# Attention loads in the order of use on two queues, and a feed-forward that takes its normalisation factor late

## The diff under test

In the attention, `pick`, `mask` and `q` are loaded on ScalarE's queue. On SyncE's queue head 0 comes ahead of the gates of group 1, the gates of group 2 ahead of all that concerns the cache, and the first cache loads are issued within the loop; the cache products begin at step 10 instead of 2. The products of the output gate (`gr`) move behind the first `peak`, and their sigmoid lies in the cache ring instead of `pexp`. In the feed-forward the matmuls take `x2 * g2` without the factor of the token; `inv` is multiplied in behind the gate product (`zz`) and behind the down product (`yd`), and not to the up product, whose factor comes in after the down product. Squares are added on VectorE and only two matmuls a norm remain. VectorE makes all low parts of the weights; GpSimd makes none. A `Sqrt` is called ahead of the end, and the stores of the result go by two queues. The diff, cut to its core:

```diff
@@ -764,8 +764,10 @@
 QUERIES_AT = {tick_at(2 * g - 5) + 6: g for g in range(2, NGROUP)}
 GATES_AT = {max(0, tick_at(2 * g - 5) - 4): g for g in range(2, NGROUP)}
 VALUES_AT = {tick_at(2 * g - 2) + 2: g for g in range(2, NGROUP)}
-SCORES_AT = {2 + 2 * c: c for c in range(NCC + 1)}
-SEXP_AT = 3 + 2 * NCC
+SCORES0 = 10
+SCORES_AT = {SCORES0 + 2 * c: c for c in range(NCC + 1)}
+CACHE_AT = {2 + 2 * i: i for i in range(CRING)}
+SEXP_AT = SCORES0 + 1 + 2 * NCC
 STURN_AT = {SEXP_AT + 1 + i: i for i in range(NCC + 1)}
 SVALUE_AT = {SEXP_AT + 2 + NCC + i: i for i in range(NCC + 1)}
 FOX_LAST = NSLOT + TIMES_LAG + 1
@@ -979,33 +981,32 @@
...
             load_gates(0)
+            load_head(0)
             load_gates(1)
-            load_head(0)
-            sp.dma_start(pick[:], d["pick"]).then_inc(c_in, 16)
-            sp.dma_start(q[:], d["gqT"].rearrange("(g p) t -> p g t", p=P)).then_inc(c_in, 16)
-            sp.dma_start(mask[:], d["gla_mask"]).then_inc(c_in, 16)
-            load_head(1)
-            load_head_values(0)
-            sp.wait_ge(filled, 6)
-            for h in range(HEADS):
-                k, e = divmod(h, 2)
-                sp.dma_start(qblk[e * HD:(e + 1) * HD, k, e * ON:(e + 1) * ON], d["qT"][h * HD:(h + 1) * HD, OP:OWN]).then_inc(qs_in, 16)
-            sp.wait_ge(filled, 13)
-            for k in range(HEADS // 2):
-                sp.dma_start(s[QPAD * k:QPAD * k + 2 * ON, 1:PAST], d["cache_f"][2 * ON * k:2 * ON * (k + 1), 0:PAST - 1]).then_inc(f_in, 16)
-            for i in range(2):
-                load_cache(i)
             load_values(0)
             sp.dma_start(st[:, 0], d["state"]).then_inc(st_in, 16)
+            load_head(1)
+            load_gates(2)
+            load_head_values(0)
             load_values(1)
-            sp.dma_start(kn[:], d["new_kT"][:, SEQ:NTOK].rearrange("(k p) t -> p k t", p=P)).then_inc(n_in, 16)
-            load_head_values(1)
-            load_cache(2)
-            i = CRING
             for step in range(NSTEP):
                 if step % NFC == 1 and 2 <= step // NFC + 1 < HEADS:
                     load_head(step // NFC + 1)
-                if step in GATES_AT:
+                if step == 1:
+                    sp.wait_ge(filled, 13)
+                    for h in range(HEADS):
+                        k, e = divmod(h, 2)
+                        sp.dma_start(qblk[e * HD:(e + 1) * HD, k, e * ON:(e + 1) * ON], d["qT"][h * HD:(h + 1) * HD, OP:OWN]).then_inc(qs_in, 16)
+                    for k in range(HEADS // 2):
+                        sp.dma_start(s[QPAD * k:QPAD * k + 2 * ON, 1:PAST], d["cache_f"][2 * ON * k:2 * ON * (k + 1), 0:PAST - 1]).then_inc(f_in, 16)
+                    sp.dma_start(kn[:], d["new_kT"][:, SEQ:NTOK].rearrange("(k p) t -> p k t", p=P)).then_inc(n_in, 16)
+                if step in CACHE_AT:
+                    if step == 2:
+                        sp.wait_ge(gate, 1 + GH)
+                    load_cache(CACHE_AT[step])
+                if step == 5:
+                    load_head_values(1)
+                if step in GATES_AT and GATES_AT[step] > 2:
...
+            act.dma_start(pick[:], d["pick"]).then_inc(c_in, 16)
+            act.dma_start(mask[:], d["gla_mask"]).then_inc(c_in, 16)
+            act.dma_start(q[:], d["gqT"].rearrange("(g p) t -> p g t", p=P)).then_inc(c_in, 16)
...
-            act.activation(pexp[:, 0, 0:GH * OWN].rearrange("p (h t) -> p h t", h=GH), gr[:], ACT.Sigmoid).then_inc(sig, 1)
+            act.activation(cache[:, 0, 0:GH * OWN].rearrange("p (h t) -> p h t", h=GH), gr[:], ACT.Sigmoid).then_inc(sig, 1)
...
-                if n == 0:
-                    dve.wait_ge(gate, 1 + GH)
...
+                if step == 0:
+                    dve.wait_ge(sig, 1)
+                    dve.tensor_scalar(gn[:], gn[:], GK ** -0.5, None, ALU.mult).then_inc(gate, 1)
+                    dve.wait_ge(gate, 1)
+                    for h in range(GH):
+                        dve.scalar_tensor_tensor(out=gr[:, h], in0=gr[:, h], scalar=gn[:, h:h + 1], in1=cache[:, 0, h * OWN:(h + 1) * OWN],
+                                                 op0=ALU.mult, op1=ALU.mult).then_inc(gate, 1)
...
-            for t in range(0, NTILE, 2):
-                subtract_high(pool, t).then_inc(w_lo_even, 1)
...
+            act.wait_ge(c_in, 32)
             for t in range(KD):
                 high_w(t + SPLIT)
+                act.wait_ge(added, t + 1)
+                act.activation(h2[:, HI, t], x2[:, t], ACT.Copy, scale=g2[:, t:t + 1]).then_inc(h_hi, 1)
                 square(t)
             root(0)
-            for k in range(KD):
-                act.wait_ge(scaled, k + 1)
-                act.activation(h2[:, HI, k], sq[:, k], ACT.Copy).then_inc(h_hi, 1)
             for n in range(NF):
-                act.wait_ge(tile_done, gate_tile(n) + 1)
+                act.wait_ge(z_made, n + 1)
                 if n >= 2:
                     act.wait_ge(silu, n - 1)
-                act.activation(sg[:, n % 2], bank(gate_tile(n)), ACT.Sigmoid).then_inc(sig, 1)
-                high_w(gate_tile(n) + SPLIT)
+                act.activation(sg[:, n % 2], zz[:, n % 2], ACT.Sigmoid).then_inc(sig, 1)
                 if n:
                     act.wait_ge(a_made, n)
                     act.activation(a2[:, HI, n - 1], act_in[:, (n - 1) % 2], ACT.Copy).then_inc(a_hi, 1)
+                high_w(gate_tile(n) + SPLIT)
                 high_w(gate_tile(n) + 1 + SPLIT)
...
+            act.activation(warm[:], eps[:], ACT.Sqrt)
...
+            for k in range(1, KD, 2):
+                act.wait_ge(y_scaled, k + 1)
+                act.dma_start(d["yT"][k * P:(k + 1) * P, :], y[:, k]).then_inc(y_stored, 16)
...
+                if t < NTILE:
+                    k = depth(t)
+                    dve.wait_ge(w_hi, t + 1)
+                    dve.tensor_tensor(wsp[:, t % SPLIT, LO, 0:k], wraw[:, t % RAW, 0:k], wsp[:, t % SPLIT, HI, 0:k].bitcast(F32),
+                                      ALU.subtract).then_inc(w_lo, 1)
+
+            def sum_squares(i, k):
+
+                dve.wait_ge(squared, KD * i + k + 1)
+                if k > 1:
+                    dve.wait_ge(sq_sum, (KD - 2) * i + k - 1)
+                dve.tensor_tensor(sq[:, 0], sq[:, 0], sq[:, k], ALU.add).then_inc(sq_sum, 1)
+
+            def low_h(k):
+                dve.wait_ge(h_hi, k + 1)
+                dve.scalar_tensor_tensor(out=h2[:, LO, k], in0=x2[:, k], scalar=g2[:, k:k + 1], in1=h2[:, HI, k].bitcast(F32),
+                                         op0=ALU.mult, op1=ALU.subtract).then_inc(h_lo, 1)
...
+            low_w(0)
             for k in range(KD):
                 dve.wait_ge(m_hi, k + 1)
                 dve.tensor_tensor(m2[:, LO, k], mraw[:, k], m2[:, HI, k].bitcast(F32), ALU.subtract).then_inc(m_lo, 1)
-            for t in range(SPLIT):
+            for t in range(1, SPLIT):
                 low_w(t)
             dve.wait_ge(x_in, 16)
+            dve.wait_ge(c_in, 32)
             for t in range(KD):
                 low_w(t + SPLIT)
                 dve.wait_ge(tile_done, t + 1)
                 dve.tensor_tensor(x2[:, t], bank(t), x2[:, t], ALU.add).then_inc(added, 1)
-            dve.wait_ge(c_in, 32)
-            invert(0)
-            for k in range(KD):
-                scale(k, 0, x2, g2, sq).then_inc(scaled, 1)
-                if k:
-                    dve.wait_ge(h_hi, k)
-                    dve.tensor_tensor(h2[:, LO, k - 1], sq[:, k - 1], h2[:, HI, k - 1].bitcast(F32), ALU.subtract).then_inc(h_lo, 1)
-            dve.wait_ge(h_hi, KD)
-            dve.tensor_tensor(h2[:, LO, KD - 1], sq[:, KD - 1], h2[:, HI, KD - 1].bitcast(F32), ALU.subtract).then_inc(h_lo, 1)
+                if t:
+                    low_h(t - 1)
+                if t > 1:
+                    sum_squares(0, t - 1)
+            low_h(KD - 1)
             for n in range(NF):
-                dve.wait_ge(sig, n + 1)
-                dve.tensor_tensor(sg[:, n % 2], bank(gate_tile(n)), sg[:, n % 2], ALU.mult).then_inc(silu, 1)
+                dve.wait_ge(tile_done, gate_tile(n) + 1)
+                if n == 0:
+                    invert(0)
+                dve.tensor_tensor(zz[:, n % 2], bank(gate_tile(n)), inv[:, 0], ALU.mult).then_inc(z_made, 1)
                 if n:
                     low_a(n - 1)
+                dve.wait_ge(sig, n + 1)
+                dve.wait_ge(z_made, n + 1)
+                dve.tensor_tensor(zz[:, n % 2], zz[:, n % 2], sg[:, n % 2], ALU.mult).then_inc(silu, 1)
+                low_w(gate_tile(n) + SPLIT)
+                dve.wait_ge(silu, n + 1)
+                dve.wait_ge(tile_done, gate_tile(n) + 2)
+                dve.tensor_tensor(act_in[:, n % 2], bank(gate_tile(n) + 1), zz[:, n % 2], ALU.mult).then_inc(a_made, 1)
                 low_w(gate_tile(n) + 1 + SPLIT)
-                dve.wait_ge(tile_done, gate_tile(n) + 2)
-                dve.wait_ge(silu, n + 1)
```

(69 more changed lines are left out.)

## What the kernel has to compute

```python
def _rmsnorm(x, g):
    y = x * lax.rsqrt(jnp.mean(jnp.square(x), axis=-1, keepdims=True) + EPS)
    return y * g
# layer: x += concat(fox, gla)(_project(_rmsnorm(x))) @ w_out
# fox: softmax(q.k/sqrt(d) + c[t] - c[s]) @ v, causal; new tokens: 4096 cached rows and themselves
# gla: S_t = diag(alpha_t) S_(t-1) + k_t^T v_t,  o_t = q_t S_t, then norm and gate silu(gr)
def _swiglu(h, w_gate, w_up, w_down):
    return (jax.nn.silu(h @ w_gate) * (h @ w_up)) @ w_down
# x += _swiglu(_rmsnorm(x)); y = _rmsnorm(x)
```

## The kernel as it stood

| | us |
|---|---|
| median of 3 runs (1056.35 to 1062.33) | 1060.13 |
| the profiled execution | 1055.69 |
| span of its slowest core | 1054.1 |
| PE busy (81%) | 852.3 |
| DVE busy (46%) | 485.7 |
| ACT busy (35%) | 367.1 |
| POOL busy (23%) | 245.2 |

### Profiler output for the unedited kernel

One profiled execution on the slowest core, in us unless ns is written; L12 is line 12 of the kernel. 1 busy time (PEld: TensorE's weight loads), 2 busy tenths in 40 slices (PEclk: granted clock), 3 DMA queues, 4 the chain that ended last, 5 costly groups with the idle time before them and its releaser, 6 DMA issues. The chain is left out here.

```text
span 1054.1 us, 16311 instructions; the slowest of 8 cores (1038.6 to 1054.1 us)
## 1 busy us (share of the span) xinstructions
PE 852.3 (81%) x5563; PEld 689.0 (65%) x5563; DVE 485.7 (46%) x815; ACT 367.1 (35%) x643; POOL 245.2 (23%) x118
## 2 busy tenths in 40 slices
PE   0699999899999999980248868877764799999995
PEld 0597687678767867870014445554544699999994
DVE  2841363561454137101748745456323367777322
ACT  2432221430341134111115455454533354445331
POOL 2460011110030012012413322222003234444430
PEclk9999999999999999995559888898886999999998
DMA  8203134311422362419897654790018435556611
GB/s 277 93 6 121 47 120 150 92 60 51 160 71 72 123 167 85 147 43 199 164 282 199 202 118 109 214 226 21 29 32 282 158 104 181 186 180 228 192 53 41
DMA packets 62031, 139.29 MB, mean 132 GB/s; under 512 B 11872, under 2 KB 30576, under 8 KB 57040
## 3 DMA queue, kind: packets, MB, share of 16 engines
q1 hardware_dynamic: 59488, 127.59, 41.4%
q10 hardware_dynamic: 2464, 10.66, 3.1%
HBM read 108.88 MB, written 29.35 MB: 131 GB/s over the span
## 5 line engine op out<-in xcount | busy, mean ns | idle before, releaser
L1938 PE MATMUL ps_ffn<-h,wsp_n 128*128 128x260 f32 x1056 | 130.3, 287 | 4.3 <-DVE h L1885 4.2
L1938 PEld LDWEIGHTS ps_ffn<-h,wsp_n 128*128 128x128 f32 x1056 | 129.8, 191 | 5.4 <-issue 5.2
L1764 POOL TENSOR_TENSOR wsp_n<-wraw_n,wsp_n 128x1024 fp32r<-128x1024 f32 (+1 forms) x34 | 90.8, 2672 | 141.9 <-ACT wsp_n L1806 141.9
L697 PE MATMUL ps_project<-h_high,w_high 128*128 128x512 f32 (+2 forms) x320 | 118.6, 371 | 2.0 <-POOL h_low L385 2.0
L697 PE MATMUL ps_project<-h_high,w_low 128*128 128x512 f32 (+2 forms) x320 | 117.1, 366 | 0.0
L697 PE MATMUL ps_project<-h_low,w_high 128*128 128x512 f32 (+2 forms) x320 | 116.7, 365 | 0.0
L385 POOL TENSOR_TENSOR h_low<-x_raw,h_high 128x2048 fp32r<-128x2048 f32 (+2 forms) x10 | 42.5, 4249 | 296.1 <-ACT h_high L425 296.1
L697 PE MATMUL ps_project<-w_high,h_high 128*128 128x512 f32 (+1 forms) x272 | 107.2, 394 | 0.0
L697 PE MATMUL ps_project<-w_low,h_high 128*128 128x512 f32 (+1 forms) x272 | 106.2, 390 | 0.0
L697 PE MATMUL ps_project<-w_high,h_low 128*128 128x512 f32 (+1 forms) x272 | 106.1, 390 | 0.0
L1066 POOL TENSOR_TENSOR kx<-kx,kr 128x1024 f32<-128x1024 f32 (+1 forms) x27 | 59.7, 2214 | 188.4 <-ACT kx L1119 188.4
(11 more groups left out here) (203 smaller groups left out, 1356.5 us busy)
## 6 DMA issues: line engine op xcount, KB each, us to landing
w_raw<-in_w_in SPq DMA_DIRECT2D x24, 512.0 KB, 13.0
wraw_n<-in_w_gate SPq DMA_DIRECT2D x22, 512.0 KB, 3.3
wraw_n<-in_w_up SPq DMA_DIRECT2D x22, 512.0 KB, 4.4
wraw_n<-in_w_down SPq DMA_DIRECT2D x16, 704.0 KB, 5.1
x_raw<-in_x_all ACTq DMA_DIRECT2D x8, 1024.0 KB, 8.9
cache<-in_cache_k SPq DMA_DIRECT2D x8, 1024.0 KB, 12.9
cache<-in_cache_v SPq DMA_DIRECT2D x8, 1024.0 KB, 8.0
out_new_kT<-stage SPq DMA_DIRECT2D x16, 256.0 KB, 3.0
```

The costliest lines, as they stand in the source:

```text
L697: last = pe.matmul(out, lhs, rhs, start=k == 0 and m == 0, stop=k == KD - 1 and m == 2)
L1764: return e.tensor_tensor(wsp[:, t % SPLIT, LO, 0:k], wraw[:, t % RAW, 0:k], wsp[:, t % SPLIT, HI, 0:k].bitcast(F32), ALU.subtract)
L1938: last = pe.matmul(bank(t), wsp[:, t % SPLIT, w, k], rhs, start=i == 0 and k == 0 and m == 0, stop=(kind != "down" or i == 1) and k == dep ...
```

## Expected

Loads were taken to set the pace at the attention's start, not TensorE (81% busy). Attention 17, gate passage 10, sums of squares 3, end 1, minus 1 for low parts gave 30 us: 1060 to 1030, range 1016 to 1044.

## Timing with the edit

Faster: a run takes 2.3% less time than it did.

The kernel after takes 1035.82 us (median of 4 runs), beside 1060.84 us for the kernel before (median of 4 runs). The ratio is 0.9765 with a 95% interval of 0.9736 to 0.9794, that is 25 us or 2.4% faster. The forecast was 1030 us with a range of 1016 to 1044, so the time lies inside it and 6 us above its middle.

The account below looks back on a forecast made before the run.

Parts of the forecast that it names:

- The attention, forecast 17 us: Attention's start: step 3 begins at about 522 instead of 542, 20 us, of which 17 counted as cache work falls into fuller steps.
- Group 2's gates ahead of the cache: Load queue at the attention's start: with these gates issued before the cache, step 3 starts 20 us earlier.
- The cache's work begun eight steps later: Attention: cache work falls into fuller steps, so only 17 of the 20 us at the start were counted.
- The cost of fuller steps, 3 us: Attention: the deduction for cache work falling into fuller steps, from 20 us down to 17.
- First scores, forecast 9 us earlier: Attention's start: VectorE's first scores, at 518.98 before, come about 9 us earlier with mask, pick and queries on the other queue.
- its worst case, of 1070 us: Whole kernel: VectorE's loop does not fit and attention gives its start back to cache loads; about 1070 us; slower: 0.03.
- The passage to the gate tiles, forecast 10 us (from 12.5): Feed-forward, output tiles to gate tiles: with the factor out, the first gate tile follows at once; 12.5 us less, 10 counted.
- VectorE makes all low parts, forecast 1 us lost: Feed-forward pairs: VectorE's loop of about 5.6 us nearly fits TensorE's 5.8 us; 1 us taken as cost.
- a loop of 7.3 us a pair: Feed-forward, part of the slower case: VectorE's loop does not fit, costing 33 us over 22 pairs; slower: 0.03.
- Sums of squares and the end, forecast 3 and 1 us: Down tiles: one or two of eight 0.44 us sums remain, saving 3 us; warmed table and second store queue save 1.

## Afterwards

### Why the prediction was right in the sum and wrong in its parts

The kernel went from 1060.84 to 1035.82 us. The main cause is at the start of the attention: the gates of the second group of gated linear attention (group 2) land early, and no cache work stands ahead of them in program order any more, so that this group starts 20.8 us earlier; with the attention's edits alone the kernel took 1045.21 us, 15.1 us less than the 1060.30 us beside it. The feed-forward's edits alone took off 9.4 us (1048.35 beside 1057.75).

- **The attention, forecast 17 us.** It measured 15.1 us. The start of group 2 was forecast 20 us earlier and came 20.8 us earlier (65.3 to 44.5 us into the attention). The size was right, the account of it was not.
- **Group 2's gates ahead of the cache, taken as what carries the 20 us.** This step of the prediction failed. That load moved alone, in the kernel before, brought group 2's start forward by 8.4 us and took 5 us off (1055.36 beside 1060.30). The whole new order of loads with the cache's products left at step 2 brings no more: group 2 starts 58.6 us into the attention, 6.7 us earlier than before, and the time stands at a ratio of 0.9861 to the kernel before, where the feed-forward alone has 0.9909.
- **The cache's work begun eight steps later, booked only as a cost of 3 us.** Its gain was put at nothing, and it is the largest single part measured. With the cache products put back to step 2 in the kernel after, group 2 started 14.1 us later and the time rose to 1046.67 us beside a before of 1060.30, a ratio of 0.9861 instead of 0.9765, so about 10 us went. VectorE's rows stand in the order of its program, and at step 1 it then waits 7.09 us for the log gates of the cache, with group 2's gates behind it. That the gates' place and the delay together gave the forecast 20 us is luck: the forecast had the one alone give them. No run has the delay without the new order of loads, so whether it would bring its 10 us by itself is open.
- **The cost of fuller steps, 3 us.** It is real. From the scores of step 28 to those of step 30 the kernel after takes 13.4 us, where the kernel before and the one with the cache products at step 2 take 8.2 and 8.1 us: the exponential of the cache (3.72 us on ScalarE) and a lower granted clock of TensorE (0.50 for some 10 us on core 4) come there. At step 20, which the exponential has left, 3 us come back (11.4 instead of 14.3 us). That leaves some 2 us of cost.
- **First scores, forecast 9 us earlier.** They came 4.2 us earlier (42.6 to 38.4), though the first use of the picks came 16.4 us earlier. By the rows there are two reasons; no run put either to the test. One is that `gr` and `gn` on ScalarE's queue end a wait of 21.0 us of ScalarE and `later` one of 10.56 us of VectorE. The other is that the output gate's products, which left this path, had cost 6 us beside GpSimd's work: a `TENSOR_SCALAR` of 4 elements a partition took 2.32 us there, and 0.17 us in its new place, where GpSimd is idle. In the kernel after the delay has passed to the operations that now run beside GpSimd: four products of 128x32 take 4.86 us instead of 0.50.
- **What the sum did not have: the give-back at head 2.** The forecast spoke of a start given back to cache loads only in its worst case, of 1070 us. From step 6 to step 11 the lead over the kernel before fell from 22.0 to 13.5 us, since head 2 is still issued behind 4 MB of cache and values. With head 2 ahead of them the kernel stood 7.8 us further on at the last scores, and took 1027.28 us beside 1057.75, a ratio of 0.9716, which is 5 us less than the kernel after by the ratios.
- **The passage to the gate tiles, forecast 10 us (from 12.5).** It brought about 5: from the end of the attention to the first `act_in` went from 67.6 to 62.2 us. The late factor itself did its work (6.5 us from the last output tile to the first `act_in`). But the sum took seven output tiles at TensorE's 2.90 us, and they went from 3.70 to 3.53 us a tile. ScalarE's high part of the weights (1.04 us), VectorE's low part (1.23), the addition (0.42), ScalarE's rounding of the sum (0.51) and its square (0.41) form a ring that TensorE does not enter. Adding before making the low part opened it: 19.0 us for the seven tiles instead of 24.7, and 1026.87 us in all, beside 1060.30. The chain of waits of the kernel before had two tiles in 7.03 us, nearly the same pace, but by another way: TensorE stood in it with 24 matmuls (2.89 us) and sums of squares (0.68 us), and taking these off left the ring of the other two engines.
- **VectorE makes all low parts, forecast 1 us lost.** The gate and up pairs got no slower (119.5 us for 21, 5.69 each; 122.4 before); the first down result came 2.8 us later behind them, so both together stayed at 129.4 to 129.5 us, and nothing was lost. The rival, a loop of 7.3 us a pair, did not appear.
- **Sums of squares and the end, forecast 3 and 1 us.** From the first down result to the first scaled output the time fell from 60.8 to 57.4 us, 3.4 of 4; behind that both kernels take some 8 us, so the second store queue shows no gain.

The sum came out 5 us too high. The passage to the gate tiles is some 5 us short of its forecast and the attention 2 us, and the other two terms are off by about 1 us or less. Inside the attention the parts are not those of the forecast: the delay's 14 us at the start stood in for what the gates' place did not bring, and the give-back at head 2 was missing.

### What to carry to other kernels

When loads limit a start, write down for each engine the order of what it waits for, beside the order of what the queue issues: a load can be early in the queue and still not help, when another wait stands ahead of its user in program order (6.7 us of an earlier start with the wait in place, 20.8 without it). Once the first late load is mended, look for the next one in the same list; here head 2 was 7.8 us more of the attention's length, and 5 us of the kernel's time, for a new place of its load. In a pipeline of splits, do not take TensorE's pitch as the time of a tile before the ring of the other engines is added up: one swap of two VectorE operations brought 8 us.

### What the runs showed of the hardware

**One engine's small operation can stand still for another's large one.** VectorE's `TENSOR_SCALAR` of 128x4 took 2.32 us beside GpSimd's products in the kernel before and 0.17 us with GpSimd idle. In the kernel after, core 4, GpSimd worked over this stretch, in which VectorE's four small products took 4.86 us:

```profile
500.53 5.87 POOL L1067 TENSOR_TENSOR kx<-kx,kr 128x1024 f32<-128x1024 f32 x2 [1.93 <-ACT kx L1123]
```

The same two products took 4.67 us on GpSimd in the kernel before, so it may be that both sides wait. The Trainium skill, SBUF — State Buffer, section "SBUF: two separate sides", says that VectorE and GpSimd share one pair of ports as "an exclusive lock, not a bandwidth split", held for a whole instruction. The trace agrees for VectorE's products of two inputs in SBUF (4.86 us against 0.50 for the four).

**A second queue passes what the first has piled up.** The mask needed 15.6 us from issue to landing before, behind gates and head 0 on SyncE's queue. On ScalarE's queue, with about as much issued on SyncE's beside it, the answer on transfers of core 4 from 475 to 500 us has (size, us to landing):

```profile
gr<-scratch_grT ACTq DMA_DIRECT2D x1, 520.0 KB, 12.1
pexp<-in_later ACTq DMA_DIRECT2D x1, 512.0 KB, 16.2
...
mask<-in_gla_mask ACTq DMA_DIRECT2D x1, 192.0 KB, 5.1
...
gn<-in_gla_norm_g ACTq DMA_DIRECT2D x1, 2.0 KB, 14.8
```

The mask lands in 5.1 us, and the 2 KB of `gn` take 14.8 us because they stand behind `gr` in the same queue. The Trainium skill, DMA: Bandwidth & Descriptors, section "Issuing engines are not separate DMA queues", says that issuing from several engines only saves issue time on the sequencer. Here the measurement decides: with the other queue, where only the 4 KB of `pick` go ahead of it, the mask landed 10.5 us sooner after its issue. The Trainium skill, DMA: Bandwidth & Descriptors, section "Queues, rings and completion order", says that each transfer engine takes turns between the queues of SyncE and ScalarE, and with that the trace agrees (5.1 us beside a loaded queue).

**An issue can take long.** With several loads of 0.5 to 1 MB ahead of it in the queue, one issue on SyncE took 12.63 us (eight issues 22.28 us in the kernel before), and all issues behind it in program order are held with it, whatever they are for. Which count of loads or bytes brings this on, no run here measured.
